# A gated DeltaNet layer on eight cores: the scale on the diagonal of a rounded matrix, and identity products left out of a triangular inverse

## The diff under test

E is written onto the diagonal of `b_half` once level 0 has used the matrix without it, so that p of every later level is (E I + B) X. The masks of all levels now hold the unit diagonal (before, only that of level 0 did), so `p_masked` already contains X's even blocks' identity, and the product of line 1339 is left out of x. The residual's product of line 1400 is left out too, as E X is then in B X.

GpSimd writes the diagonal with two selects (`affine_select`, new instructions) in a head: after its second subtraction that of group 0, after its fourth that of group 1. Each waits for p of level 0 of its group and for GpSimd's own subtraction. TensorE has a new wait ahead of p of level 1, for the select of the group (`bdiag`).

```
@@ constants
-        unit = 1.0 * (r == c) if level == 0 else 0.0
+        unit = 1.0 * (r == c)
@@ pe_inverse, p
+                if lv == 1:
+                    pe.wait_ge(bdiag, h * 2 + q + 1)
@@ pe_inverse, x
-                pe.matmul(packed(2 + q, q, 1 << lv), core.id_h[:, :], halves(x_h, q, 1 << lv, 0), start=True, stop=False)
                 for u in range(a, b):
                     mm = pe.matmul(bank[2 + q][:, (u - a) * P // 2:(u - a + 1) * P // 2], y_h[:, u, :], pm[:, q, u - a, :],
-                                   start=False, stop=(u == b - 1))
+                                   start=True, stop=True)
@@ pe_inverse, residual
-                pe.matmul(quad(4 + vb % 2, b - a), id_e[:, :], x_h[:, a:b, :], start=True, stop=False)
-                pe.matmul(quad(4 + vb % 2, b - a), core.id_h[:, :], id_n2e[:, :].unsqueeze(1).broadcast_to([P, b - a, P]), start=False, stop=False)
+                pe.matmul(quad(4 + vb % 2, b - a), core.id_h[:, :], id_n2e[:, :].unsqueeze(1).broadcast_to([P, b - a, P]), start=True, stop=False)
@@ pool_body, in the loop over the four blocks vb, behind the subtraction
+                if vb % 2:
+                    q = vb // 2
+                    first, last = UG[q]
+                    pool.wait_ge(pd, h * 2 * LEVELS + q + 1)
+                    pool.wait_ge(bld, h * 4 + vb + 1)
+                    pool.affine_select(out=b_h[:, first:last, :], in_=b_h[:, first:last, :], pattern=[[0, last - first], [-1, P]],
+                                       compare_op=ALU.not_equal, fill=E_SCALE, base=0, channel_multiplier=1).then_inc(bdiag, 1)
```

More of the change, by code:

```diff
@@ L1153, in delta_net @@
         rdy, stt, sel, oad, osum, zst, ynd, fin = core.sem("dn_r_made"), core.sem("dn_state_made"), core.sem("dn_state_selected"), core.sem("dn_o_added"), core.sem("dn_o_summed"), core.sem("dn_o_stat"), core.sem("dn_o_normed"), core.sem("dn_y_made")
-        dqd, bld = core.sem("dn_decq_made"), core.sem("dn_b_rest")
+        dqd, bld, bdiag = core.sem("dn_decq_made"), core.sem("dn_b_rest"), core.sem("dn_b_diagonal")
         xsd, mtd, msd = core.sem("dn_solved"), core.sem("dn_transitions"), core.sem("dn_block_state")
```

## What the kernel has to compute

```
a_mat = where(strict, beta_i * (k_i . k_j) * decay_ij, 0)
sol   = triangular_solve(a_mat, [v * beta, k * beta * exp(g)], lower=True, unit_diagonal=True)
```

## Where the time went without the edit

| | |
|---|---|
| median of 3 runs | 1103.98 us |
| the 3 runs | 1101.42, 1103.98, 1120.07 us |
| the profiled execution | 1101.05 us |
| its span, slowest core (core 6) | 1099.1 us |
| spans of the 8 cores | 1080.5 to 1099.1 us |
| mean granted clock, core 6 | 0.953 of full speed |

### One profiled run, no edit

The page is one execution under the profiler, slowest core; times in us unless marked ns, Lnnn a source line. Parts: engine busy times, 40 slices in busy tenths (PEclk is TensorE's granted clock), DMA queues, the critical chain, the costliest instruction groups (busy, mean ns, idle before and its releaser), DMA issues. The chain is left out here.

```text
span 1099.1 us, 21973 instructions; the slowest of 8 cores (1080.5 to 1099.1 us)
## 1 busy us (share of the span) xinstructions
PE 983.7 (90%) x8671; PEld 855.0 (78%) x8671; DVE 679.2 (62%) x1536; ACT 468.3 (43%) x1181; POOL 177.4 (16%) x160
## 2 busy tenths in 40 slices
PE   5699899997959988998999999889988988989998
PEld 3378778874847876977978878768877878989998
DVE  2339944641668687696686876876965744247630
ACT  3244343333345465564754654655646442020000
POOL 0000100102330340341232303303412200000000
PEclk9599889998979999999999999999999899889999
DMA  9967865611110110111101101101111930799944
GB/s 279 317 210 211 283 212 191 199 72 39 58 44 1 56 45 1 58 43 57 44 1 56 45 1 56 45 1 57 44 38 34 317 136 1 235 322 293 306 156 147
DMA packets 32202, 129.40 MB, mean 118 GB/s; under 512 B 4564, under 2 KB 7204, under 8 KB 28005
## 3 DMA queue, kind: packets, MB, share of 16 engines
q1 hardware_dynamic: 32101, 128.00, 35.7%
HBM read 127.35 MB, written 0.63 MB: 116 GB/s over the span
## 5 line engine op out<-in xcount | busy, mean ns | idle before, releaser
L1240 PE MATMUL dn_bank<-h_hi,dn_w_lo 128*128 128x440 f32 (+1 forms) x384 | 149.0, 388 | 0.0
L1240 PE MATMUL dn_bank<-h_hi,dn_w_hi 128*128 128x440 f32 (+1 forms) x384 | 146.2, 381 | 0.7 <-ACT conv_in L1568 0.7
L1240 PE MATMUL dn_bank<-h_lo,dn_w_hi 128*128 128x440 f32 (+1 forms) x384 | 144.2, 376 | 0.0
L1972 POOL TENSOR_TENSOR decay_rows<-decay_rows,constants 128x512 f32<-128x512 f32 (+1 forms) x32 | 37.9, 1216 | 275.2 <-DMA decay_rows<-decay_rows_dram 275.2
L1827 DVE TENSOR_TENSOR p_masked<-dn_bank,constants 128x448 f16<-128x448 f32 x96 | 52.2, 585 | 46.1 <-PE dn_bank L1327 45.5
L1240 PEld LDWEIGHTS dn_bank<-h_hi,dn_w_hi 128*128 128x128 f32 x384 | 73.7, 192 | 3.6 <-issue 1.1
L1240 PEld LDWEIGHTS dn_bank<-h_lo,dn_w_hi 128*128 128x128 f32 x384 | 73.4, 191 | 3.2
L1240 PEld LDWEIGHTS dn_bank<-h_hi,dn_w_lo 128*128 128x128 f32 x384 | 73.4, 191 | 2.9
L1728 DVE SCALAR_TENSOR_TENSOR v_conv<-conv_in,vectors,v_conv 128x436 f32<-128x436 f32 (+2 forms) x96 | 74.1, 771 | 1.7
L1634 ACT ACTIVATE y_half<-dn_bank 128x448 f16<-128x448 f32 x112 | 53.6, 533 | 41.4 <-PE dn_bank L1354 40.6
L1631 ACT ACTIVATE x_half<-dn_bank 128x448 f16<-128x448 f32 x96 | 44.3, 513 | 62.5 <-PE dn_bank L1341 62.5
(11 more groups left out here) (350 smaller groups left out, 2328.2 us busy)
## 6 DMA issues: line engine op xcount, KB each, us to landing
ffn_w_ada<-in_w_ada SPq DMA_DIRECT2D x16, 1024.0 KB, 6.9
dn_w_next<-in_w_up SPq DMA_DIRECT2D x24, 512.0 KB, 5.3
down_w<-in_w_down SPq DMA_DIRECT2D x8, 1408.0 KB, 11.5
late_w<-in_w_up SPq DMA_DIRECT2D x20, 512.0 KB, 5.4
mix_w_ada<-in_w_ada SPq DMA_DIRECT2D x8, 1024.0 KB, 12.7
dn_w_raw<-in_w_dn SPq DMA_DIRECT2D x16, 512.0 KB, 4.8
decay_rows<-decay_rows_dram SPq DMA_DIRECT2D x8, 960.0 KB, 4.6
x_line<-in_x_line SPq DMA_DIRECT2D x8, 659.0 KB, 22.4
```

The source lines that it names most:

```text
L1240: mm = pe.matmul(out, (w_lo if v == 2 else w_hi)[tile][:, k, :], (core.h_lo if v == 1 else core.h_hi)[:, k, t0:t0 + n], start=(k == 0 and ...
L1972: pool.tensor_tensor(rows[:, a:b, :], rows[:, a:b, :], mats[:, C_NEG, :].unsqueeze(1).broadcast_to([P, b - a, P]), ALU.add).then_inc(rows_ ...
```

## Expected

TensorE, busy 90% of the span, was taken as the main limit, with other limits by level. Gains of 1.27 us a head, 10.2 over eight, gave 1090.9, plus half the 2.9 us median difference: 1093, range 1083 to 1107.

## On the chip

Change in run time: -0.53%.

The changed kernel takes 0.9947 of the time of the kernel before, with a 95% interval of 0.9926 to 0.9969: faster by about half a percent, clear of no change and well inside 2%. The profiled execution took 1097.58 us where 1101.05 stood before; the forecast for that execution was 1090.9. (The ratios leave out slow executions, with a die at a lower granted clock; the profiled ones of e8 to e10 were slow behind the last solve, 212 to 214 us on the mean core against 198 in the others, and not in the stretches compared, where the mean granted clock was 0.98 to 1.00 on all cores of all kernels.)

What follows compares the result with a forecast made beforehand.

Steps and rivals of the forecast that it cites:

- which identity products count: Identity products of x, per head: 0.17 us in each of levels 1, 2, 4, 5, nothing in 3, 0.21 in 6.
- The feared limit in level 4: VectorE's convolution ends only 0.09 us before level 5's masks, perhaps capping the gain there; 0.17 us was taken anyway.
- (b): All removed product slots count: 2.65 us a head, 21 us, time 1080; chance 0.09.
- (c): Products hidden nearly everywhere; only level 6 and one residual count, 0.42 us a head, time 1097 to 1098; chance 0.14.
- the first residual: Its identity product delays VectorE's first scaled residual behind level 6; removal gains 0.21 us a head.
- the selects' price: GpSimd's two selects at 1.3 ns a column, 2.16 us together, bounds 1.57 to 3.77 us.
- the wait in heads 1 to 7: TensorE's 0.4 us delay for the second select before level 1 fits 0.57 us of cover and costs nothing.
- Rival (a): Selects at 2.1 ns a column or more delay level 1 and eat the gain; 1102.4 us at 2.27 ns; chance 0.25.
- Head 0 has over 3 us of cover, as VectorE convolves there before it masks.: In head 0, VectorE's convolution ahead of the masks would hide the wait for the selects.
- I charge nothing: The shifted GpSimd split meeting VectorE's level 1 convolution costs nothing; up to 0.2 us a head at the upper price.
- The rule of the Trainium skill: GpSimd shares SBUF interfaces with VectorE; each meeting would cost 0.4 us, 2.8 us over seven heads, gain 7.4 us.
- No DMA is added, moved or taken away.: Stages behind the inverse, waiting on one another and on DMAs, shift as a whole, with no DMA cost.

Runs made afterwards that it cites:

- e8: The kernel before with 48 empty instructions at the head of TensorE's program; 0.9993 of the kernel before (0.9939 to 1.0047).
- e10: Changed kernel with the v-weight split held behind the third convolution, o's scaling behind the turned keys, 48 empty TensorE instructions ahead; 0.9893 of the kernel before.
- e1: The kernel before plus only the two selects (writing 0) and TensorE's wait for them; 1.004 of the kernel before (0.9998 to 1.0083).
- e3: The changed kernel with GpSimd's split of the next v weights held back until the third convolution is through; 0.9913 of the kernel before.
- e4: The changed kernel with 64 empty instructions at the head of TensorE's program; 0.9959 of the kernel before (0.9939 to 0.9979).
- e7: The kernel before with 32 empty instructions at the head of TensorE's program; 0.9989 of the kernel before (0.9971 to 1.0008).
- e9: The changed kernel with 48 empty instructions at the head of TensorE's program; no ratio, 569.65 us from first p to last solve.
- e2: The changed kernel without the selects and TensorE's wait, so X lacks its identity part; 0.9922 of the kernel before (0.9905 to 0.9938).

## Afterwards

### Why the prediction was right or wrong

The time forecast, 1093 us, and its range held the outcome; the likeliest gain, 10.2 us, was about twice what came (0.53% of 1101 us is 5.8). That the time fell where it was forecast is partly luck: the levels gave nearly what was forecast for them, and three places that the forecast had at nothing took much of it back. By its steps:

- **Right: which identity products count.** Levels 1, 2, 4 and 5 shortened by 0.18, 0.16, 0.16 and 0.17 us (0.17 forecast), level 3 by nothing, the last residual gave 0.16, the x of level 6 about 0.2. The feared limit in level 4 didn't bite. Rivals (b), all slots, and (c), hidden everywhere, fall.
- **Mis-sized: the first residual**, about 0.1 instead of 0.21 us: VectorE's convolution was late next. Levels and refinement together gave 8.9 us, not 10.2.
- **Right: the selects' price and the wait in heads 1 to 7.** 979 and 865 ns are 1.84 us for both (2.16 taken, bounds 1.57 to 3.77); TensorE waits for the second select for 0.80 us in head 0, hidden behind the convolution, and for up to 0.46 in head 7 on one core. Rival (a) falls with its condition.
- **Wrong: "Head 0 has over 3 us of cover, as VectorE convolves there before it masks."** The cover was right and the split was not asked about: moved behind the selects, it lands on that same convolution, which the prediction took for cover. It cost 2.7 us (e1 and e3).
- **Wrong: "I charge nothing" for meetings of GpSimd and VectorE.** I placed the moved split beside a convolution in level 1, where there was room, and didn't list what the new instructions themselves run beside. The first select meets the scaling of o, 0.37 us in each of seven heads. The row for it stood in the trace of before, as 425 ns in one head and 700 in the others. The price was misread too: in the earlier trace rows the two did not share the time, the second step stood until GpSimd's sum was through, so that 0.4 us is what was left of that sum and not the price of a meeting.
- The rule of the Trainium skill that I weighed (GPSIMD Engine Reference, section 8, Key points) spoke for the clash, and I set it aside for want of a place. By it the estimate was 2.8 us, for the moved split in seven heads; the runs show 5.3 (2.7 + 2.6), at two other meetings, as a VectorE instruction there waits until GpSimd's is through.
- **Wrong: "No DMA is added, moved or taken away."** None of the program's is; but with 128 fewer instructions, TensorE's fetches move, and two stores of key rows are hit in place of one. Of the 2.7 us on the mean core (the last but one column of the first table) 1.8 lie behind heads 1, 3 and 6, the three that were hit (+1.6, +2.7, -2.5). e4 and e7 to e9 show that the count of instructions ahead moves the fetches. The other 0.9 lie behind heads whose store took its usual time, and were not followed through; one such case in the kernel before is again a meeting of VectorE and GpSimd (behind head 0, core 1 against core 0: the scaling of k is 0.29 us later, a convolution step then takes 1.21 us in place of 0.67 beside a GpSimd sum, the statistics of o 1.52 in place of 0.68 beside its copy into `y_half`, and the first p comes 1.24 us later).

So the 8.9 us of the levels met 2.7 in head 0, 2.4 to 2.6 for the scaling of o, about 1 for the rest ahead of level 1, most of which is the clock as far as e2 shows, and 2.7 behind the solves: nothing on the mean core of the two profiled executions. Over all executions the parts add up otherwise: e2 without the selects gains 0.78%, e1 with nothing but them costs 0.4% (its interval reaches from nothing to 0.83%), and the 0.4% that are left lie within the interval measured for the whole change. So the half percent needs no help from before's hit behind head 6; whether that hit, with the clock behind it, adds to it on the slowest cores is not shown, as e8, built to take the hit away, did not resolve it. Comparing e8 with e9 in heads without a hit, the change itself wins some 0.7 us in a middle head and loses 2.7 in head 0.

Still open: how much of the 0.53% is the fetches' chance, and why 8 of the 20 stores with a fetch beside them are not delayed.

### What to carry to other kernels

When work is put on GpSimd, list what VectorE runs beside every new and every moved instruction: in these runs a VectorE operation on SBUF tensors alone waited until GpSimd's ended (a convolution step of 0.67 us took 2.63), and masks, which read PSUM, didn't (two of them took 1.08 us beside a split and 1.09 without), so the place for GpSimd's work is beside the latter. A removed product is worth what no other engine covers, and at the first residual the next limit was 0.1 us away, so a second gain in the same place has to be worked out anew. Compare kernels by stages as well as by totals, since a change in the number of instructions moves the fetches, and with them microseconds, between places that have nothing to do with the change. And read the granted clock of a stretch before its length is explained: cores where it fell and cores where it didn't are two groups here, 7.3 and 6.1 to 6.6 us.

### What the hardware showed that I had not expected

- VectorE and GpSimd don't share the time between two SBUF instructions, they take turns by whole instructions: the scaling of o took 425 ns alone, 700 beside a subtraction, 1071 beside a select; four convolution steps 2.80 us alone and 5.41 beside the split. It holds for a VectorE step with one tensor input as well (0.44 us, 1.27 beside the cast in e1), and a GpSimd instruction with one input blocks like one with two.
- Every 5.5 KB store that took 1.9 to 3.8 us in place of 1.25 had a fetch of instructions, one packet of 16 KB, beginning between 0.2 us before and 1.8 us behind it, at the same head on all eight cores; 8 of the 20 stores with such a fetch were not stretched.
- A wait can cost twice: behind head 6 of the kernel before TensorE had 0.02 us of work in 3.80 on core 3, and the granted clock was 0.50 for the next 6.8 us.
- GpSimd's affine select costs 1.1 ns a column in fp16 (979 ns for 896), half of its subtraction's 2.27.
